# Self-attention with the probabilities as the stationary matmul operand, and score banks in two sets of three, in an encoder layer

## The diff under test

The probabilities become the stationary operand: for each key tile four blocks of 128 keys x 128 queries are loaded, and V with a column of ones beside it (129 columns) moves past each, so that the output has queries on partitions and the denominator in its 129th column. The work of VectorE and of the narrow matmuls on the sums goes away. The output of a unit lies in two banks, is copied out by VectorE, divided there, and transposed by TensorE after the last unit (64 transposes of 128x128). Scores are held in two sets of three banks, and one exponential covers 1536 columns (342 in all in place of 512). Around it, the memory tokens and half of their weights are loaded while attention still runs, the residual is loaded in an order that puts its first tiles ahead of one weight load, and the first blocks of each down projection wait for the rows of the hidden layer one by one.

```diff
-    V = B(76, [64, 256], BF16)
+
+    V = B(76, [64, 258], BF16)
...
+    GS, NB = 3, 2
+    pp = [B(188 + GS * i, [GS, 512], BF16) for i in range(4)]
+    o_tok = B(172, [64, 128], BF16)
+    o_raw = [B(200 + 2.25 * i, [4, 129], F32) for i in range(2)]
+    o_rec = [B(204.5 + 0.25 * i, [4], F32) for i in range(2)]
     units = [(h, qt) for qt in range(2) for h in range(8)]
     NU = len(units)
-    NP = 32
-    NG = NP * NU
+    NS = 64 * NU
+    NG = -(-NS // GS)
+    OTB = (2, 5)
...
+    def group(g):
+
+        return range(GS * g, min(GS * (g + 1), NS))
+
+    def out_at(j):
+
+        return 512 * 6 + 129 * j if j < 3 else 512 * 7
...
+        LATE_Q = next(g for g in range(6, 12) if g % NB == NB - 1)
+
         def scores(g):
-            h, qt = units[g // NP]
-            w.wait_ge(sg("q_cp"), 4 * (qt + 1))
+            if g < NB:
+                w.wait_ge(sg("q_scl"), 8)
+                w.wait_ge(sg("q_cp"), 7)
+            else:
+                w.wait_ge(sg("exp"), g - NB + 1)
+            if g == LATE_Q:
+                q_tr(7)
+                w.wait_ge(sg("q_cp"), 8)
             w.wait_ge(sg("k_cp"), NT)
-            if g < 2:
-                w.wait_ge(sg("q_scl"), 8)
-            else:
-                w.wait_ge(sg("exp"), g - 1)
-            for i in range(2):
-                kt = (g % NP) * 2 + i
-                m = mm(bank(SB2[g % 2] + i), KT[:, h // 4, kt * 128:(kt + 1) * 128], QT[:, h, qt * 512:(qt + 1) * 512], True, True)
+            for i, n in enumerate(group(g)):
+                (h, qt), kt = units[n // 64], n % 64
+                m = mm(bank(GS * (g % NB) + i), KT[:, h // 4, kt * 128:(kt + 1) * 128], QT[:, h, qt * 512:(qt + 1) * 512], True, True)
             m.then_inc(sg("scores"), 1)
...
+        def values(g, u):
+
+            hk = units[u][0] // 4
+            mine = [(i, n % 64) for i, n in enumerate(group(g)) if n // 64 == u]
+            for j in (3, 0, 1, 2):
+                if mine[0][1] == 0:
+                    w.wait_ge(sg("o_raw"), 2 * (u - 1) + (1 if j == 3 else 2))
+                for i, kt in mine:
+                    m = pe.matmul(psum[:, out_at(j):out_at(j) + 129], lhsT=pp[g % 4][:, i, j * 128:(j + 1) * 128],
+                                  rhs=V[:, kt, 128 * hk:128 * hk + 129], start=(kt == 0 and j in (3, 0)), stop=kt == 63,
+                                  skip_group_check=True)
+                if mine[-1][1] == 63 and j in (3, 2):
+                    m.then_inc(sg("av"), 1)
+            return m
+
+        for g in range(NB):
             scores(g)
+        w.wait_ge(sg("const"), 5)
+        ahead = NB
         for g in range(NG):
-            ui, gp = divmod(g, NP)
-            h, qt = units[ui]
-            ob, lb = 4 + ui % 2, 6 + ui % 2
-            if g + 2 < NG:
-                scores(g + 2)
+            if ahead <= g + NB and ahead < NG:
+                scores(ahead)
+                ahead += 1
             w.wait_ge(sg("exp"), g + 1)
-            if gp == 0:
-                w.wait_ge(sg("attn_out"), ui - 1)
-                w.wait_ge(sg("q_cp"), 7 + min(ui, 1))
-            for i in range(2):
-                kt = gp * 2 + i
-                m = mm(bank(ob), V[:, kt, (h // 4) * 128:(h // 4 + 1) * 128], pp[g % 8][:, i], kt == 0, kt == 63)
-            if gp == NP - 1:
-                m.then_inc(sg("attn_av"), 1)
-            if gp % 4 == 3:
-                w.wait_ge(sg("const"), 6)
-                for j in range(4):
-                    m = pe.matmul(psum[32 * j:32 * j + 32, 512 * lb:512 * lb + 512], lhsT=w32b, rhs=pp[(g - 3 + j) % 8][:, 1],
-                                  start=gp == 3, stop=gp == NP - 1, tile_position=(0, 32 * j))
-                m.then_inc(sg("quad"), 1)
-            if g == 3:
-                q_tr(7)
-            if ui > 0 and gp == 6:
-                part_sum(ui - 1)
+            for k, u in enumerate(sorted({n // 64 for n in group(g)})):
+                if k == 1 and ahead < NG:
+                    scores(ahead)
+                    ahead += 1
+                m = values(g, u)
+            if g == (NS - 33) // GS:
+                m.then_inc(sg("v_half"), 1)
...
+        def o_tr(tt):
+            w.wait_ge(sg("o_done"), 8 if tt < 4 else NU)
+            w.wait_ge(sg("exp"), NG)
+            w.wait_ge(sg("at_cp"), tt - 1)
+            for h in range(8):
+                i = tr(bank16(OTB[tt % 2])[:, h * 128:(h + 1) * 128], o_tok[:, 8 * tt + h])
+            i.then_inc(sg("o_tr"), 1)
...
         def mem_stat():
             w.wait_ge(sg("msq"), 4)
+            w.wait_ge(sg("at_cp"), 8)
             for c in range(16):
                 i = mm(psum[:, 512 * 5:512 * 5 + 256], ones, msq[:, c], c == 0, c == 15)
             i.then_inc(sg("mem_stat"), 1)
 
         def mem_proj(mt, half):
             w.wait_ge(sg("memn"), 16)
-            w.wait_ge(sg("d_wmkv"), 16)
+            w.wait_ge(sg("at_cp"), 8)
+            w.wait_ge(sg("d_wmkv0"), 16)
+            w.wait_ge(sg("d_wmkv1"), 16)
...
+        zu(0)
         p3_mm(0)
-        part_sum(NU - 1)
-        zu(0)
+        o_tr(0)
+        o_tr(1)
         p3_mm(1)
+        o_tr(2)
+        o_tr(3)
         for i in range(1, 4):
             p3_mm(2 * i)
             p3_tr(2 * i - 2)
+            if i == 1:
+                o_tr(4)
+                o_tr(5)
             p3_mm(2 * i + 1)
             p3_tr(2 * i - 1)
+            if i == 1:
+                o_tr(6)
+                o_tr(7)
...
-            w.wait_ge(sg("hid"), 32 * (b // 32 + 1))
+            G = b // 32
             w.wait_ge(sg("xdown"), b - 1)
             for j in range(16):
+                if b % 32 < 2:
+                    w.wait_ge(sg("hid"), t * 8 + j + 1 if G == 0 and j < 8 else 32 * G + 2 * j + t + 1)
...
+            ev(V[:, T * 4 + sub].rearrange("p (a b) -> p a b", b=129)[:, :, 0:128],
+               psum[:, 512 * KVB[sub] + 256:512 * KVB[sub] + 512].rearrange("p (a b) -> p a b", b=128), AF.Copy,
+               scale=r).then_inc(sg("kv_out"), 1)
...
+            n = len(group(g))
             w.wait_ge(sg("scores"), g + 1)
-            if g >= 8:
-                w.wait_ge(sg("quad"), (g - 8) // 4 + 1)
-                w.wait_ge(sg("acc"), g - 7)
-            ev(pp[g % 8], bank(SB2[g % 2], 2).rearrange("p (a b) -> p a b", b=512), AF.Exp, scale=SCALE).then_inc(sg("exp"), 1)
+            ev(pp[g % 4][:, 0:n], bank(GS * (g % NB), n).rearrange("p (a b) -> p a b", b=512), AF.Exp, scale=SCALE).then_inc(sg("exp"), 1)
...
+        dve.memset(V[:, :, 128:129], 1.0).then_inc(sg("const"), 1)
...
+        def out_copy(u, k):
+
+            w.wait_ge(sg("av"), 2 * u + k + 1)
+            if k == 0:
+                dve.tensor_copy(out=o_raw[u % 2][:, 3], in_=psum[:, 512 * 7:512 * 7 + 129]).then_inc(sg("o_raw"), 1)
+            else:
+                dve.tensor_copy(out=o_raw[u % 2][:, 0:3].rearrange("p a b -> p (a b)"),
+                                in_=psum[:, 512 * 6:512 * 6 + 387]).then_inc(sg("o_raw"), 1)
+
+        def out_norm(u):
+
+            h, qt = units[u]
+            lo, den = (0, 128) if h < 4 else (1, 0)
+            w.wait_ge(sg("o_raw"), 2 * u + 2)
+            dve.reciprocal(out=o_rec[u % 2], in_=o_raw[u % 2][:, :, den]).then_inc(step.up(), 1)
             own()
-            w.wait_ge(sg("attn_av"), ui + 1)
-            tt_(attnT[:, h, qt * 512:(qt + 1) * 512], bank(4 + ui % 2), rl2, ALU.mult).then_inc(sg("attn_out"), 1)
-
...
+            tt_(o_tok.rearrange("p (t h) d -> p t h d", h=8)[:, 4 * qt:4 * qt + 4, h], o_raw[u % 2][:, :, lo:lo + 128],
+                bc(o_rec[u % 2].unsqueeze(2), [128, 4, 128]), ALU.mult).then_inc(sg("o_done"), 1)
+
+        q_copy(7)
+        w.wait_ge(sg("rbc_sd"), 2)
+        for o in range(2):
+            dve.reciprocal(out=r_bc[o], in_=r_bc[o]).then_inc(step.up(), 1)
+        w.wait_ge(sg("exp"), 1)
+        for u in range(NU):
+            for i in range(3 * u, min(3 * u + 3, 32)):
+                h_step(i)
+            out_copy(u, 0)
+            out_copy(u, 1)
+            out_norm(u)
...
+        def o_copy(tt):
+            w.wait_ge(sg("o_tr"), tt + 1)
+            dve.tensor_copy(out=attnT[:, :, tt * 128:(tt + 1) * 128],
+                            in_=bank16(OTB[tt % 2]).rearrange("p (h j) -> p h j", j=128)).then_inc(sg("at_cp"), 1)
...
+                if m == OUT0 - 1:
+                    w.wait_ge(sg("d_xres10"), 16)
...
+        w.wait_ge(sg("scores"), (12 * 64 - 1) // GS + 1)
+        load(wmkv[:, 0:8], wmkv_d[:, 0:8, :], sg("d_wmkv0"))
         w.wait_ge(sg("scores"), NG)
-        load(wmkv, wmkv_d, sg("d_wmkv"))
+        load(wmkv[:, 8:16], wmkv_d[:, 8:16, :], sg("d_wmkv1"))
...
-        w.wait_ge(sg("attn_av"), NU)
+        w.wait_ge(sg("v_half"), 1)
         load(memT, memT_d, sg("d_mem"))
-        w.wait_ge(sg("br_mm"), 96)
-        w.wait_ge(sg("merged"), 32)
+        w.wait_ge(sg("gate_mm"), 96)
         for t in range(2):
             for cg in range(4):
+                if cg == 2:
```

(59 more changed lines are left out.)

## The computation

```python
h = rms_norm(x, norm_mix[l])
q, k, v, zg, qm, gate_logits = jnp.split(h @ w_in[l], SPLIT_IDX, axis=-1)
q = apply_axial_rope(rms_norm(q...), cos, sin); k = apply_axial_rope(rms_norm(k...), cos, sin)
q = q * HEAD_DIM ** -0.5
s = jnp.einsum('bqgrd,bkgd->bgrqk', qblk, k).astype(jnp.float32)
p = jax.nn.softmax(s, axis=-1).astype(v.dtype)
y_attn = jnp.einsum('bgrqk,bkgd->bqgrd', p, v) ... @ w_attn_o[l]
y_gmlp = chunked_gmlp(jax.nn.gelu(zg), ...) @ w_gmlp_o[l]
y_mem = memory_attention(qm, rms_norm(mem, mem_norm[l]) @ w_mem_kv[l], ...) @ w_mem_o[l]
x = x + (g_a * y_attn + g_g * y_gmlp + g_m * y_mem) @ w_out[l]
x = x + jnp.square(jax.nn.relu(rms_norm(x, norm_ffn[l]) @ w_ffn_up[l])) @ w_ffn_down[l]
```

## Baseline

| what | value |
|---|---|
| median of 3 runs | 2583.64 us (fastest 2583.45) |
| the profiled execution: its own time / span of its slowest core | 2579.76 us / 2578.2 us |
| TensorE matmul busy (PE) | 2452.3 us, 95% of the span |
| VectorE (DVE) / ScalarE (ACT) busy | 1086.5 us, 42% / 935.6 us, 36% |
| DMA queues | 201.35 MB, mean 78 GB/s |

### One profiled run, no edit

One profiled execution on the slowest core, in us unless ns is written; L12 is line 12 of the kernel. 1 busy time (PEld: TensorE's weight loads), 2 busy tenths in 40 slices (PEclk: granted clock), 3 DMA queues, 4 the chain that ended last, 5 costly groups with the idle time before them and its releaser, 6 DMA issues.

```text
span 2578.2 us, 33243 instructions; the slowest of 8 cores (2571.1 to 2578.2 us)
## 1 busy us (share of the span) xinstructions
PE 2452.3 (95%) x12108; PEld 1065.5 (41%) x12108; DVE 1086.5 (42%) x1685; ACT 935.6 (36%) x1216; POOL 51.5 (2%) x100
## 2 busy tenths in 40 slices
PE   5999989999999997799999997999999999999998
PEld 2444443333333333344444443444444444444443
DVE  2666678888887754532222221431212121112211
ACT  3666459999999954311111111211001001100100
POOL 1000000000000000000000000000000000000000
PEclk8999999999999998899999998999999999999999
DMA  9999332000000043153443445524334334334342
GB/s 183 178 188 185 74 51 51 26 25 26 18 17 1 1 99 65 33 99 66 78 86 66 78 89 161 98 43 89 66 70 95 66 66 91 73 66 86 78 98 98
DMA packets 27423, 201.35 MB, mean 78 GB/s; under 512 B 2944, under 2 KB 3200, under 8 KB 15104
## 3 DMA queue, kind: packets, MB, share of 16 engines
q0 software_dynamic: 13824, 153.26, 32.4%
q1 hardware_dynamic: 13440, 45.97, 5.6%
HBM read 344.09 MB, written 8.39 MB: 137 GB/s over the span
## 4 chain that ended last, share of the span: by engine, by line
PE 89%; DMA 4%; DVE 3%; ACT 2%; issue 2%; POOL 0%; DVEq 0%; ACTq 0%; SPq 0%; POOLq 0%
PE psum L274 86%; PE psum L428 2%; ACT arena L717 2%; DMA arena<-memT 1%; DMA arena<-xT_own 1%; DMA arena<-xT_all 1%; DVE arena L986 1%; PE psum L300 1%; PE psum L277 0%; DVE arena L1410 0%; DVE arena L1237 0%; ACT L717 0%; DVE arena L1248 0%; DVE arena L1302 0%; DVE arena L1415 0%
## 5 line engine op out<-in xcount | busy, mean ns | idle before, releaser
L274 PE MATMUL psum<-arena 128*128 128x512 bf16 (+3 forms) x10820 | 2387.0, 378 | 101.2 <-ACT arena L717 32.4
L274 PEld LDWEIGHTS psum<-arena 128*128 128x128 bf16 (+1 forms) x10820 | 1028.5, 100 | 1402.8 <-issue 287.5
L717 ACT ACTIVATE arena<-psum 128x1024 bf16<-128x1024 f32 (+1 forms) x798 | 674.3, 877 | 1219.8 <-PE psum L274 1168.5
L986 DVE TENSOR_TENSOR arena<-arena 128x512 f32<-128x512 f32 (+6 forms) x958 | 642.0, 682 | 470.0 <-ACT arena L717 415.8
L986 DVE TENSOR_TENSOR arena<-arena,psum 128x512 f32<-128x512 f32 x288 | 197.8, 687 | 809.2 <-PE psum L274 734.9
L717 ACT ACTIVATE arena<-arena 128x512 f32<-128x512 f32 (+6 forms) x180 | 158.6, 902 | 199.6 <-DVE arena L986 122.4
L717 ACT ACTIVATE arena<-psum,arena 128x256 f32<-128x256 f32 (+4 forms) x213 | 76.0, 433 | 48.1 <-PE psum L274 38.7
L1162 DVE RECIPROCAL arena<-psum 128x128 f32<-128x128 f32 x64 | 60.4, 948 | 3.7 <-PE psum L274 3.7
L717 ACT ACT_TABLE_LOAD x25 | 32.1, 1283 | 55.9 <-DVE arena L1237 20.7
L428 PE MATMUL psum<-arena 128*32 128x512 bf16 x512 | 51.2, 390 | 0.0
L428 PEld LDWEIGHTS psum<-arena 128*32 128x32 bf16 x512 | 13.2, 93 | 54.3 <-issue 54.3
(11 more groups left out here) (41 smaller groups left out, 141.1 us busy)
## 6 DMA issues: line engine op xcount, KB each, us to landing
arena<-wp POOLq DMA_DIRECT2D x16, 2048.0 KB, 15.0
arena<-wup POOLq DMA_DIRECT2D x16, 2048.0 KB, 14.1
arena<-wdn POOLq DMA_DIRECT2D x16, 2048.0 KB, 14.3
arena<-xT_all POOLq DMA_DIRECT2D x30, 1024.0 KB, 11.9
arena<-wq SPq DMA_DIRECT2D x16, 512.0 KB, 12.4
arena<-xT_own SPq DMA_DIRECT2D x16, 512.0 KB, 3.5
arena<-wout POOLq DMA_DIRECT2D x4, 2048.0 KB, 16.1
arena<-xT_own SPq DMA_DIRECT2D x8, 1024.0 KB, 24.3
```

What stands on the lines that cost most here:

```text
L274: return pe.matmul(out, lhsT=lhsT, rhs=rhs, start=start, stop=stop)
L717: return act.activation(out=out, in_=in_, func=func, **kw)
L986: return dve.tensor_tensor(out=out, in0=in0, in1=in1, op=op)
```

## Timing with the edit

The edit saved 4.1% of the run time.

The changed kernel takes 2485.58 us (median of 4 runs, 2478.41 to 2491.16) where the kernel before takes 2583.55: 98 us less, 0.9621 of it. Over the fast runs alone, so without one of the kernel before that took 2679.09 us, the ratio on record is 0.9594, 95% interval 0.9537 to 0.9651. The prediction was 2504, between 2465 and 2550.

A forecast was written before the change was run, and what follows sets the result against it. Attention was taken as bound by ScalarE's exponentials, with TensorE just under. From 2583.6 us, less 42 (attention), 24 (memory tokens), 16 (residual) and 4 (finer waits), plus 6 (transposes, unit boundaries): about 2504 us, 8 in 10 between 2465 and 2550.

The forecast's parts named there:

- 42 were forecast: Attention: 342 exponentials of 1536 columns take 499 us against 16 x 33.82 = 541 us, 42 us less.
- taking TensorE work away gains little unless ScalarE gets faster too: Attention: a 1024-column exponential takes 1.022 us of a 1.057 us group, so ScalarE leaves TensorE only some 0.03 us.
- An exponential of 1536 columns: Attention on ScalarE: 1.45 us each with 0.01 us between, 499 us for 342.
- The term for TensorE: Attention: twelve 129-column matmuls at 55 to 65 ns make a group 1.31 to 1.43 us, just under ScalarE's 1.46.
- the rival: Attention: stationary loads not hidden, 100 ns a pair, attention 633 us, kernel about 2636; slower by over 2% given 0.07.
- The memory tokens: After attention: the wait for their load, 33.96 us of the chain, lies on the path; loading earlier takes 24 us back.
- the transposes: Transposes of the attention output, together with unit boundaries: 6 us added.
- The residual: Outside attention: the wait for its load, 31.35 us, lies on the path; loading ahead of a competing weight load returns 16 us.
- The finer waits of the MLP: Waits made finer: 4 us taken back.

## Afterwards

### Why the prediction was right, and where its terms were not

**The total came out near because errors of opposite sign partly cancelled, which was luck.** The forecast was 2504 us, 80 less than before; the kernel takes 2485.58, 98 less. Core 1, 100 us shorter, shows 80 in attention (42 were forecast), none from the last exponential to the gate matmuls, where the memory branch runs (24 were forecast; it is 2 longer), and 27 in the output projection and the MLP (20 were forecast); the start costs 5. The 38 us too few in attention outweighed the 24 too many.

**The main cause: attention, from the first exponential to the last, went from TensorE's pace to ScalarE's and from 543.5 us to 463.5.** Before, TensorE formed half of the softmax denominators by narrow matmuls, and ScalarE waited 26.5 us for it between 385 and 835 us. With these matmuls, the fp32 sums over partitions and the waits for them taken out of the old kernel, its groups and VectorE's additions left as they were, attention fell to 491.8 us. The new dataflow, where a column of ones beside V gives the denominator within the output matmul, took 486.7 us with groups of two key tiles (one group is what one exponential covers), and 463.5 with groups of three as the change has it. So some 57 us come from the new dataflow and 23 from the larger group; relieving TensorE alone gave 52 in the old kernel. That ScalarE now sets the pace was shown by leaving out nearly half of the output matmuls: 461.5 us, with 49 us of TensorE waiting for ScalarE. The lead is narrow: by the distances of its matmuls TensorE needs about 457 us itself (an estimate from 216.6 and 57.5 ns, below), so a faster ScalarE alone would gain some 6 us.

**The step that failed: "taking TensorE work away gains little unless ScalarE gets faster too".** The prediction took the mean record of an exponential, 1.022 us, as ScalarE's pace and found it nearly equal to the 1.057 us of a group. But consecutive records overlap. At the start of attention, in the trace before (start us, us, what, count):

```profile
375.09 1.94 ACT L717 ACTIVATE arena<-psum 128x1024 bf16<-128x1024 f32 x2
```

Two took 1.94 us, so the second came 0.92 us after the first. ScalarE had up to 0.14 us of room in each group, and taking work from TensorE alone gave 52 us, 0.10 for each of 512 groups. The Trainium skill states such an overlap on its page "ScalarE: Activation LUTs", section "What ACT_TABLE_LOAD costs": with immediate operands 186 ns and 0.833 ns for each column, and an overlap of about 93 ns back to back. The records here differ by 0.83 ns a column (1022 and 596 ns at 1024 and 512 columns) and overlap by 0.10 us (1.022 less 0.92), which agrees; the fixed part, 0.17 us, is a little under the page's.

**The term that this mis-sized.** An exponential of 1536 columns was put at 1.45 us and 0.01 between, 499 us for 342. A record that stands alone is indeed 1.45, but the pace is 1.348 (459.8 us busy over 341), which gives 461; measured 463.5.

**The term for TensorE was right, on a row that showed less than it was read for.** 55 to 65 ns were allowed for an output matmul of 129 columns with its own stationary block, after a row of sixteen short matmuls in 0.80 us. Only eight of those sixteen have 128 columns; the other eight have one:

```profile
L274 PE MATMUL psum<-arena 128*128 128x128 bf16 x8 | 0.8, 216 | 0.7 <-DVE arena L1294 0.7
L274 PE MATMUL psum<-arena 128*128 128x1 bf16 x8 | 0.7, 164 | 0.0
```

So its 50 ns on the average said little of 129 columns, and that the range held was in part luck. In one of the last groups the twelve of them begin at 839.88 us and the next scores at 840.57, 57.5 ns each: the loads are hidden, and the rival, loads not hidden behind such short matmuls and 100 ns a pair, did not come about. TensorE's timeline in the changed kernel (start us, us, what, count):

```profile
839.88 0.84 PE L426 MATMUL psum<-arena 128*128 128x129 bf16 x12
840.57 0.81 PE L284 MATMUL psum<-arena 128*128 128x512 bf16 x3
```

The Trainium skill, "TensorE: Matmul & The Clock Gate", section "Back-to-back issue gap", gives two figures. Its formula, N / 2.4 + 2.5 ns, which it calls that of an isolated matmul, gives 56 ns for 129 columns and 216 for 512. The trace agrees with it even in a stream: 57.5, and 216.6 in the MLP (873.36 us over 4032). Its sustained figures, 81 ns at 128 and 131 at 512, are not what these runs show. By 81 ns a group of three would take 0.65 + 0.97 = 1.62 us on TensorE, above ScalarE's 1.348, an estimate that the measured stage rules out.

**The memory tokens: 24 us forecast, none came.** The chain of waits showed a transfer of 33.96 us, and the prediction took most of its length for its price. ScalarE had been idle for it for 1.3 us; the projections of the memory queries and of the gMLP ran beside it. Nor had the transposes, for which with the units' edges 6 us were allowed, eaten a gain: with the memory loads put back into the changed kernel the stretch from the last exponential to the gate matmuls stayed at 194.4 us. TensorE does wait in it for the normalised tokens, 10.9 us before and 10.0 after; in the changed kernel ScalarE begins their squares 45 us after they have landed, because other work stands ahead of them in its program.

**The residual: 16 us forecast, 22 came.** Here TensorE itself stood idle, once for 22.4 us, before; after, 2.9 at most. With the order of the loads put back the output projection went from 139.3 to 159.4 us. The finer waits of the MLP were put at 4 us; that stage is 4.7 shorter, but they were not tried alone.

**What stays open.** The first exponential comes 5 us later. Between the last square of Q (364.70 us before, 365.22 after) and the first exponential there are 10.4 us before and 14.9 after; the first scores now wait for seven of the copies of Q in place of four, which would do this, but it was not tried alone. Nor is it known why the old kernel without its denominators' matmuls took 491.8 us for attention, and the new dataflow in groups of two 486.7, where 512 exponentials every 0.92 us would be 471: in the first they came every 0.96 us in an unbroken row of 33, while VectorE still made its additions, and in the second the chain of waits ran 86% over TensorE.

### What to carry to other kernels

Read an engine's pace from the distance between starts of back-to-back instructions, not from their mean length: where records overlap, an engine that looks full may have room. Where two engines are nearly level, as here with waits of 2.2 and 1.5 us, leave work out of one and see whether the stage gets shorter. Price a wait by how long the engine that sets the pace stood idle for it, not by the length of the transfer that the chain names. A softmax denominator that comes out of a matmul as one more column costs one column of it; the sums on the side cost 52 us here, on the engine that set the pace.

### What the runs showed of the hardware

A matmul of 129 columns with a new 128x128 stationary block came every 57.5 ns, twelve in a row, though the record of each load is 97 ns long: here the loads added no time of their own. Exponentials of 1024 columns from PSUM have records of 1.02 us and came 0.92 us apart at the closest; those of 1536 came every 1.348 us, with a mean record of 1.551. A third bank in an exponential was by that worth 2% of ScalarE's time (two of 1536 columns for three of 1024: 2 x 1.348 against 3 x 0.92 us), an estimate of 11 us, and 23 us in the stage; of the other 12, ScalarE's waits for TensorE with groups of two (6.1 us, against 2.2 with three) are a part, and the rest was not taken apart.
